# First norm's squares ahead of the block sums, and the fourth modulation block as row products on TensorE

**Trace summary.** The page is one execution under the profiler, slowest core; times in us unless marked ns, Lnnn a source line. Parts: engine busy times, 40 slices in busy tenths (PEclk is TensorE's granted clock), DMA queues, the critical chain, the costliest instruction groups (busy, mean ns, idle before and its releaser), DMA issues.

```text
span 3081.9 us, 31564 instructions
## 1 busy us (share of the span) xinstructions
PE 2857.2 (93%) x12039; PEld 1700.1 (55%) x12039; DVE 1331.3 (43%) x1983; ACT 605.6 (20%) x1215; POOL 578.0 (19%) x439
## 2 busy tenths in 40 slices
PE   4999967969997999689999999999999999999998
PEld 3444442745444333234554468888645554588887
DVE  4345539467733111223411167771223212477741
ACT  2132230310111111032323022210122221222211
POOL 1000002231101233200000125543200000154352
PEclk7999979989997999899999999999999999999999
DMA  6110004259835999602101222222221121222221
GB/s 243 55 55 28 1 1 169 79 208 336 295 120 189 392 388 370 249 31 82 52 31 55 82 83 83 82 76 75 74 82 55 35 74 55 82 82 83 65 93 48
DMA packets 174721, 365.06 MB, mean 118 GB/s; under 512 B 16428, under 2 KB 96842, under 8 KB 160966
## 3 DMA queue, kind: packets, MB, share of 16 engines
q1 hardware_dynamic: 144032, 285.23, 25.9%
q0 software_dynamic: 28928, 72.41, 6.6%
q10 hardware_dynamic: 1613, 5.39, 0.5%
HBM read 403.49 MB, written 16.78 MB: 136 GB/s over the span
## 4 chain that ended last, share of the span: by engine, by line
PE 83%; DVE 7%; DMA 6%; issue 2%; ACT 2%; ACTq 0%; POOL 0%; SPq 0%; DVEq 0%; POOLq 0%
PE PSALL L497 35%; PE PSALL L2444 24%; PE PSALL L1705 5%; PE PSALL L1728 2%; PE PSALL L466 2%; DMA W<-in_ada_w 2%; DMA AR<-in_w_ada 2%; PE PSALL L2013 1%; PE PSALL L1177 1%; PE PSALL L785 1%; PE PSALL L804 1%; DVE TMP L476 1%; PE PSALL L1694 1%; DVE AR L338 1%; PE PSALL L511 1%
## 5 line engine op out<-in xcount | busy, mean ns | idle before, releaser
L497 PE MATMUL PSALL<-HN,W 128*128 128x512 f32 x1440 | 664.1, 613 | 8.8 <-DVE HN L479 7.9
L497 PEld LDWEIGHTS PSALL<-HN,W 128*128 128x128 f32 x1440 | 273.9, 196 | 353.3 <-issue 334.5
L497 PE MATMUL PSALL<-AR,W 128*128 128x512 f32 x752 | 327.6, 593 | 1.8 <-ACT AR L2312 1.8
L2444 PE MATMUL PSALL<-AR,W 128*128 128x256 f32 x1376 | 313.8, 379 | 4.9 <-DVE AR L2612 4.9
L2444 PEld LDWEIGHTS PSALL<-AR,W 128*128 128x128 f32 x1376 | 261.4, 190 | 41.0 <-issue 5.7
L497 PEld LDWEIGHTS PSALL<-AR,W 128*128 128x128 f32 x752 | 142.5, 190 | 181.2 <-issue 181.2
L2404 POOL TENSOR_TENSOR AR<-W 128x512 f32<-128x512 f32 x22 | 28.5, 1296 | 1005.6 <-DMA W<-in_w_up 795.1
L2444 PE MATMUL PSALL<-HN,W 128*128 128x256 f32 x672 | 158.8, 379 | 0.0
L497 PE MATMUL PSALL<-W,HN 128*128 128x512 f32 x320 | 142.1, 602 | 4.4 <-DVE W L1135 4.4
L2444 PEld LDWEIGHTS PSALL<-HN,W 128*128 128x128 f32 x672 | 127.7, 190 | 18.2 <-issue 1.0
L2444 PE MATMUL PSALL<-AR 128*128 128x256 f32 x528 | 118.9, 379 | 0.0
(11 more groups left out here) (539 smaller groups left out, 3859.1 us busy)
## 6 DMA issues: line engine op xcount, KB each, us to landing
W<-in_w_up SPq DMA_DIRECT2D x60, 1024.0 KB, 11.9
W<-in_w_in SPq DMA_DIRECT2D x24, 2048.0 KB
AR<-in_w_ada POOLq DMA_DIRECT2D x24, 2048.0 KB, 9.1
W<-in_w_down SPq DMA_DIRECT2D x16, 1408.0 KB, 8.1
W<-in_ada_w SPq DMA_DIRECT2D x32, 512.0 KB, 5.2
W<-in_w_gate SPq DMA_DIRECT2D x16, 1024.0 KB, 9.1
W<-in_w_down SPq DMA_DIRECT2D x16, 1024.0 KB, 11.0
AR<-in_w_gate SPq DMA_DIRECT2D x16, 1024.0 KB, 9.3
```

Of the source, the lines that this page charges most:

```text
L497: mm = pe.matmul(o, l, r, start=(i == 0), stop=(i == len(products) - 1))
L2444: mm = pe.matmul(o, w[:, j, :], moving[:, j, :], start=(fresh and j == 0), stop=(j == n - 1), skip_group_check=True)
```

**Old kernel.**

| quantity | value |
|---|---|
| median of 3 runs | 3089.61 us (3089.34 to 3094.66) |
| profiled execution, its own time | 3083.65 us |
| its span | 3081.9 us |
| mean granted TensorE clock | 0.955 of full |
| TensorE busy | 2857.2 us (93%) |
| VectorE busy | 1331.3 us (43%) |
| ScalarE busy | 605.6 us (20%) |
| GpSimd busy | 578.0 us (19%) |
| chain that ended last | PE 83%, DVE 7%, DMA 6%, issue 2%, ACT 2% |

**Task.**

```python
c_act = jax.nn.silu(c.astype(jnp.float32))
mod = c_act @ ada_w[l].astype(jnp.float32) + ada_b[l].astype(jnp.float32)
sh1, sc1, gt1, sh2, sc2, gt2 = [m[:, None, :] for m in jnp.split(mod, N_MOD, axis=-1)]
hn = rmsnorm(h_res, norm_mix_g[l]) * (1.0 + sc1) + sh1
h_res = h_res + gt1 * hybrid_mixer(hn, w_in[l], ...)   # starts with hn @ w_in
```

**Modification.** TensorE sums block 0, then the first four squares, then multiplies block 3 by `c` itself: eight products whose output is one row repeated over 32 partitions, in four partition groups of one bank. The other four squares follow, then the column sums of blocks 1 and 2. ScalarE copies the four partial rows out after the reciprocal root, and TensorE adds them up and turns them into columns. VectorE sums three blocks instead of four. The slot of block 3 is released by TensorE; the counts of later waits are moved accordingly.

```diff
--- before.py
+++ after.py
@@ -47,6 +47,7 @@
 L_BLOCKS = 4 + 1 + 6 + 2 + 11
 ADA_MID = N_ADA - ADA_FIRST
 ADA_LATE = LAYERS * N_ADA
+ADA_DVE = ADA_FIRST - 1
 
 HROWS = 64
 OVERFLOW = 16
@@ -340,7 +341,7 @@
 
         def ada_block_pe(pe, b):
 
-            pe.wait_ge(ada_acc, b + 1 if b < ADA_FIRST else b + 1 - ADA_MID)
+            pe.wait_ge(ada_acc, b + 1 if b < ADA_DVE else b + 1 - ADA_MID - (ADA_FIRST - ADA_DVE))
             bank, c0 = (5, 4 * b) if b < N_ADA else (7, 4 * (b - N_ADA))
             for j in range(4):
                 mm = pe.matmul(PS[bank][:, c0 + j:c0 + j + 1], ada_sums(b)[:, j * P:(j + 1) * P], ones[:, 0:1], start=True, stop=True)
@@ -348,7 +349,7 @@
 
         def ada_first_dve(dve, own):
             dve.wait_ge(cact_ready, 1)
-            for b in range(ADA_FIRST):
+            for b in range(ADA_DVE):
                 arrived(dve, b, None)
                 ada_block_dve(dve, own, b, slot(b), CACT[:, 0, :])
             dve.wait_ge(ada_sum, ADA_FIRST)
@@ -366,7 +367,7 @@
                 arrived(pool, B1 + n, None)
             for i in range(ADA_LATE):
                 if i >= 2:
-                    pool.wait_ge(ada_acc, ADA_FIRST + i - 1)
+                    pool.wait_ge(ada_acc, ADA_DVE + i - 1)
                 layer, j = divmod(i, N_ADA)
                 src = rows(a["w_ada_2"][layer], 512 * j, 512)
                 pool.dma_start(AB[:, i % 2, :].rearrange("p (k n) -> p k n", n=512), src).then_inc(ada_in[i % 2], 16)
@@ -378,7 +379,7 @@
         def ada_late_dve(dve, own, c, out):
             n = 4 * ADA_FIRST
             if not out and c == 0:
-                dve.wait_ge(ada_row, ADA_MID + 1)
+                dve.wait_ge(ada_row, ADA_MID + 2)
                 own(dve.tensor_tensor(MOD[:, n:NMOD], MOD[:, n:NMOD], VEC[:, 0, V_ADAB + n:V_ADAB + NMOD], ALU.add))
                 gain_dve(dve, own, 1, VEC[:, 0, V_GFFN:V_GFFN + KC])
                 dve.sem_inc(mod_ready, 1)
@@ -408,13 +409,13 @@
                 w = rows(a["ada_w"][0], 512 * (ADA_FIRST + i), 512)
                 for q in range(QUARTERS):
                     if i >= 1:
-                        sp.wait_ge(ada_part, QUARTERS * (i - 1) + q + 1)
+                        sp.wait_ge(ada_part, QUARTERS * (i - 1) + q + 2)
                     sp.dma_start(MID[:, q, :, :], w[:, 2 * q:2 * q + 2, :]).then_inc(y_gathered[q], 16)
 
         def mid_pe(pe):
 
             def columns(i):
-                pe.wait_ge(ada_row, i + 1)
+                pe.wait_ge(ada_row, i + 2)
                 for j in range(4):
                     mm = pe.matmul(PS[7][:, 4 * i + j:4 * i + j + 1], TMP[:, i % 2, j * P:(j + 1) * P], QUADS[:, :], start=True, stop=True)
                 mm.then_inc(ada_sum, 1)
@@ -422,7 +423,7 @@
             pe.wait_ge(gd_lower, len(UNITS))
             for i in range(ADA_MID):
                 if i >= 2:
-                    pe.wait_ge(ada_row, i - 1)
+                    pe.wait_ge(ada_row, i)
                 for q in range(QUARTERS):
                     pe.wait_ge(y_gathered[q], 16 * (i + 1))
                     for k in (2 * q, 2 * q + 1):
@@ -436,7 +437,7 @@
 
         def mid_act(act):
             for i in range(ADA_MID):
-                act.wait_ge(ada_part, QUARTERS * (i + 1))
+                act.wait_ge(ada_part, QUARTERS * (i + 1) + 1)
                 if i >= 2:
                     act.wait_ge(ada_sum, ADA_FIRST + i - 1)
                 act.activation(TMP[:, i % 2, :], PS[4 + i % 2][:, :], ACT.Copy).then_inc(ada_row, 1)
@@ -465,6 +466,34 @@
             pe.wait_ge(sq_ready, k * KC + c + 1)
             pe.matmul(PS[6][:, :], ones, squares[:, c % 2, :], start=(c == 0),
                       stop=(c in (NEXT_EARLY - 1, KC - 1)), skip_group_check=True).then_inc(ss_done, 1)
+
+        def first_norm_pe(pe):
+
+            b, w = ADA_DVE, slot(ADA_DVE)
+            ada_block_pe(pe, 0)
+            for c in range(4):
+                square_pe(pe, 0, c)
+            arrived(pe, b, None)
+            for k in range(KC):
+                g = k % 4
+                mm = pe.matmul(PS[4][32 * g:32 * g + 32, :], CACT[:, 0, k:k + 1].to_broadcast([P, 32]), w[:, k, :], start=(k < 4), stop=(k >= 4))
+            mm.then_inc(ada_part, 1)
+            for c in range(4, KC):
+                square_pe(pe, 0, c)
+            for i in range(1, ADA_DVE):
+                ada_block_pe(pe, i)
+            pe.wait_ge(ada_row, 1)
+            for j in range(4):
+                mm = pe.matmul(PS[5][:, 4 * b + j:4 * b + j + 1], ada_sums(b)[:, j * P:(j + 1) * P], QUADS[:, :], start=True, stop=True)
+            mm.then_inc(ada_sum, 1)
+
+        def first_norm_act(act, own):
+            act.preload_act_table_set("natural_log_exp_and_others")
+            for c in range(KC):
+                square_act(act, 0, c)
+            rstd_act(act, own, 0)
+            act.wait_ge(ada_part, 1)
+            act.activation(ada_sums(ADA_DVE), PS[4][:, :], ACT.Copy).then_inc(ada_row, 1)
 
         def norm_pe(pe, k):
             for c in range(KC):
@@ -2683,7 +2712,7 @@
 
         def merge_sp(sp):
             n = B1 + 22
-            load(sp, n, None, block1_parts(n), (ada_part, QUARTERS * ADA_MID))
+            load(sp, n, None, block1_parts(n), (ada_part, QUARTERS * ADA_MID + 1))
             for n in (B1 + 20, B1 + 21):
                 load(sp, n, None, block1_parts(n), block1_after(n - RING))
             for first in ((23, 24, 25), (26, 27)):
@@ -2695,7 +2724,7 @@
         def block1_after(n):
             if n in (B1 + 17, B1 + 18):
                 return gd_intra, 8
-            return (ada_acc, n + 1) if n < ADA_FIRST else (proj_done, BLOCK1_END[n - B1] + 1)
+            return (ada_part, 1) if n == ADA_DVE else (ada_acc, n + 1) if n < ADA_FIRST else (proj_done, BLOCK1_END[n - B1] + 1)
 
         def layer_parts(L, j):
             n = LB + j
@@ -2778,9 +2807,7 @@
         def _(pe):
             setup_pe(pe)
             pe.wait_ge(h_ready, KC)
-            for b in range(ADA_FIRST):
-                ada_block_pe(pe, b)
-            norm_pe(pe, 0)
+            first_norm_pe(pe)
             pe.wait_ge(consts_in, N_CONST)
             for t in range(NT):
                 group(pe, t, None, token_products(GW, t, HN), (hn_ready, 0))
@@ -2849,7 +2876,7 @@
             act.wait_ge(filled, 9)
             setup_act(act)
             act.wait_ge(h_ready, KC)
-            norm_act(act, own, 0)
+            first_norm_act(act, own)
             for t in range(NT):
                 act.activation(GT[:, t, :], take(act, t, None)[:, 0:64], ACT.Copy).then_inc(proj_taken, 1)
             conv_act(act, 8, 0, 4, BQK)
```

**Effect.** The kernel needs nearly the same time, 0.35% less.

| | median | runs | clock of the profiled run |
|---|---|---|---|
| before | 3091.95 us (3085.72 to 3101.15) | 13 | 0.955 |
| after | 3081.81 us (3071.09 to 3089.16) | 13 | 0.956 |

The ratio of after to before is 0.9965, with a 95% interval of 0.9953 to 0.9977. That is 10.8 us less, with bounds of 7.1 and 14.5 us (the distance of the ratio from 1, times 3091.95 us). The profiled execution has a span of 3075.3 us, 6.6 us less than before.

A forecast was written before the change was run, and what follows sets the result against it. The prediction took the serial path opening the kernel as the bound, with TensorE's projections hanging on it: the norm starts at 52.3 instead of 60.05 us, so 3089.6 - 7.7 = 3081.9 us, range 3078.5 to 3086.0.

The forecast's parts named there:

- one path with both halves in it: Kernel's opening: block 3 landing, row products, four squares, root, copy, columns, bias and gain; norm starts 7.7 us sooner.
- The step that was mis-sized: TensorE's eight row products after block 3 lands: 5.5 us, from 39.5 to 45.0 us.
- The clock: During the row products in the opening: at the lower level, doubling the full-clock cost of 4.2 or about 2.1 us.
- The rival that would have made the kernel slower: Opening: sixteen unoverlapped records of 0.85 us, squares of 1.7 us, norm at 63.5, total 3093.1 us; chance of slower 0.06.
- four of the eight squares left the serial path: Opening: four squares move into TensorE's idle time before block 3 lands; all eight took 9.74 us.
- so did VectorE's fourth block: Opening: VectorE ends with block 2 near 41 us and leaves the path; its fourth block ended at 46.9 us.
- block 3 landed: Loads in the opening: block 3 lands at 38.5 to 39.9 us, taken as 39.5 us.
- the four later squares: TensorE after the row products: near 0.95 us each at full clock, ending at 48.8 us.
- root, copy, column sums, bias and gain: Behind the later squares: root 1.4 us, copy 0.60, last columns 1, bias and gain 0.5.
- The norm started: VectorE's norm at the end of the opening: starts at 52.3 instead of 60.05 us, 7.7 us less.
- the gain is carried to the end: Behind the opening: nothing changes, and TensorE carries the 7.7 us to the kernel's end.

**Why the prediction was right, and which of its terms were off.**

The kernel became 10.8 us faster (bounds 7.1 and 14.5) where 7.7 us were forecast; its median of 3081.81 us meets the forecast 3081.9 us closely by luck: the median of before lay 2.3 us higher over thirteen runs than over the three that the forecast started from. The timed runs do not tell 7.7 from 10.8 us; the traces show where the forecast was too small.

**The main cause is the squares.** Before, TensorE took the eight squares of the first norm only after VectorE's fourth block had been summed, 9.74 us on the serial path, although the squares' input had long been there. With all eight squares moved right behind the sum of block 0, and nothing else changed, VectorE's norm started 20.2 us after VectorE's start on block 1 (the second block of the modulation's matrix), against 31.0 us before and 20.0 us with the whole change; the time fell by 10.8 to 22.0 us. The squares took ScalarE's reciprocal root off the path with them, and bias and gain (0.4 us) came onto it. So the order of the squares alone brings 10.8 of the 11.0 us by which the opening, from block 1 to the norm, became shorter.

**The row products add 0.2 us to that,** in one trace each; the timed runs do not separate the two kernels. The forecast described one path with both halves in it and did not ask what each would bring alone. With the row products alone the norm started 27.0 us after block 1, 3.9 us sooner than before, and the time was the same within -5.3 and +2.2 us. Once all squares are ahead, VectorE's block 3 ends 17.9 us after block 1 and needs 1.9 us of column sums. The row products must wait for block 3 to land, 10.9 us after block 1; behind them (1.93 us) come four squares (3.77 us), the root (1.4), a copy (0.5) and the column sums (1.1). These two paths end within 0.2 us of each other, which is why one half takes all of the gain. The row products could bring more with all eight squares ahead of them, which no run here had: with the squares moved alone they ended 12.5 us after block 1, and with products (1.9), copy and column sums behind that, the norm would by estimate start 16.5 to 18 us after block 1 instead of 20.0.

**The step that was mis-sized** is the row products: 5.5 us were forecast, a middle between two and four groups overlapping, partly at the lower clock. They took 1.93 us. With all eight in one group they took 7.05 us, so the ratio is 3.7: four groups work side by side almost fully. With neighbouring products put into the same group they took 2.54 us, so the order did not bring the serial time back. The Trainium skill, in "TensorE: Matmul & The Clock Gate", Part 3 (Packing small matmuls), says that products with few output rows run at the same time when each is put at another 32-partition stretch of the output; the trace agrees, with 1.93 against 7.05 us.

**The clock** was taken to be at the lower level when block 3 lands. It had risen by then: the clock is 1.00 from 40 to 45 us where it was 0.50 before. In these traces the four early squares account for it. With them TensorE worked from 31.0 to 37.8 us, and the clock rose near the end of that, ahead of the products. With the squares put back behind the sums and the row products left as they are, TensorE waited 7.93 us for block 3, the products began at a clock of 0.50 and took 3.50 us. The upper level is not certain to last through the products: with neighbouring products in the same group, the early squares ended by 35.7 us, TensorE waited 4.08 us for block 3, and the clock fell during the products. The rival that would have made the kernel slower, sixteen records one after the other at the lower clock (13.6 us), did not occur; its terms put the norm at 63.4 us, not 63.5.

**What was right:** four of the eight squares left the serial path, and so did VectorE's fourth block; block 3 landed at 38.6 us where 38.5 to 39.9 were estimated; the four later squares took 3.77 us where 3.8 were forecast; root, copy, column sums, bias and gain came to 3.4 us where 3.5 were. The norm started at 47.7 us where 52.3 was forecast: 3.6 us of the difference are the products, and the rest is mostly the landing of block 3, 0.9 us sooner than assumed. The norm had started at 60.05 us before; of these 12.3 us, 1.3 are loads at the start that landed sooner in the traced execution.

**That the gain is carried to the end** is supported and not proved term by term: the timed 10.8 us agree with the 11.0 us in the opening. In the one pair of traces the spans differ by 6.6 us only; one stretch at the lower clock, over work that ran at the upper one before, gave back 4.6 us. With runs of one kernel spread over 18 us, no trace pair settles whether any fixed part is lost behind the opening.

**What to carry to other kernels.**

When an engine has two jobs in its program order, ask which has its input first: a reduction that was queued behind another engine's slow sums cost its full 9.7 us, and moving three lines gave the whole gain. Before crediting a change with two parts, draw the serial path of each part alone; here the two paths ended 0.2 us apart, so that the larger edit added next to nothing beside the small one. Size the gain from a distance inside the changed stretch, counted from an event that the change doesn't touch, and confirm it by many timed runs, since the spans of single executions scatter by more than the gain.

**What the runs showed of the hardware.**

Row products into 32 partitions each, 128 x 512 float32, took 7.05 us for eight in one partition group and 1.93 us in four groups, at the upper clock in both. Neighbours in the same group did not block the others: in that order the eight took 2.54 us, with the clock at a mean of 0.66 over 40 to 45 us. The clock can fall in the middle of such a batch: records of the same form took 592 ns ahead of its fall and 1061 ns behind it.
